# Two choices of 64 tokens to a slot on two halves of TensorE, norm weights as PSUM rows, row copies issued by ACT

## The chip, the cores and the metric

One core of a Trainium2 chip runs the kernel. The metric is the device time of one launch in microseconds. The kernel before took 3645.42 us (median of 3 runs, 3643.37 to 3648.16).

## What is computed

One inference step of a decoder layer: 1024 prompt tokens in one sequence and 32 sample tokens (8 sequences of 4, each with a paged cache of 2048 keys). RMSNorm, one input projection, sparse attention over the 256 best keys beside retention, an output projection, a residual; then a feed-forward part that picks single neurons for each token, and a last RMSNorm. That part takes most of the time. Cut to what matters (everything is float32):

```python
def peer_ffn(x, w_q, sub_keys_1, sub_keys_2, u_emb, v_emb):   # u_emb, v_emb: 16384 rows of 1024
    q = (xb @ w_q).reshape(B, 8, 2, 64)                       # 8 heads
    v1, i1 = top_k(q[:, :, 0] @ sub_keys_1.T, 16)             # 16 of 128 keys, twice
    v2, i2 = top_k(q[:, :, 1] @ sub_keys_2.T, 16)
    sv, si = top_k(all 256 sums v1 + v2, 16)                  # 16 choices to a head: 128 to a token
    eid  = expert numbers of the choices
    gate = softmax(sv)
    hval = einsum('thkd,td->thk', u_emb[eid], xb)             # xb: the normed token
    coef = gate * gelu(hval)
    return einsum('thk,thkd->td', coef, v_emb[eid])
y = rms_norm(h + peer_ffn(rms_norm(h, norm_w), ...), final_norm_w)
```

## The kernel before

The 1024 prompt tokens are 8 tiles of 128 tokens, and the 32 sample tokens a ninth tile (`SAMPLE`, t = 8). The launch first projects all tiles (to some 565 us), and then runs three streams beside each other. **Front(t)** is attention and retention of tile t: scores and top-k on VectorE (line 1439 and 1440 are its rounds), softmax, values. **Back(t)** is the output projection, the residual `h1`, the norm (`norm`, line 1493, into `xn`), the peer queries and the choice of the 128 experts of each token (`top`, `best`, `pick`). **Units(t)** gather and use the experts: a tile has 128 slots, a unit is a pair of slots, 64 units to a tile.

A slot is one choice of each of the 128 tokens. GpSimd gathers 128 rows of 8 KB (u and v of one expert beside each other) into one of the 8 buffers of `ring` (line 1924). VectorE multiplies the u half with the normed tokens in `xn` and sums along the row, one number for each partition (`unit`, line 1577). ScalarE makes gelu of it (line 1834), the coefficient (1837), and a 128 x 128 diagonal matrix `diag` of the coefficients (1844, four buffers). TensorE multiplies that diagonal with the two 512-wide halves of the v half and adds into `yacc`, two PSUM banks that hold the 128 tokens of the tile (`sums`, line 1099). Each finished slot counts up `row_used`; GpSimd waits for it before it gathers into the buffer again (`pool.wait_ge(row_used, n - RING + 1)`), and ScalarE before it writes a `diag` buffer again. A float32 matmul is two records in the trace, so that a unit has 8 matmul records of 512 columns.

The sample tile has 32 tokens with 128 choices each; its rows are spread four choices to a slot over the 128 partitions, and it has 32 slots. For that, three DMAs of the sync engine (SP, line 882) copy `xn` from the first 32 partitions to the others.

The order of all steps is a list that `make_schedule` makes ahead of the launch with costs written in the code: it simulates the two engines P (TensorE) and D (VectorE) and takes the step that can start first, and among those close together the one with the earliest due time. Each engine then runs its steps strictly in the list's order, with semaphore waits. `sums` is priced at 1.75 us a slot there, a gather at `ROW` = 2.62 us. PSUM has four short banks that all short-lived results claim in turn (`claim`, `release`), two long ones, and the two of `yacc`.

Both norms multiply by a weight row. SP loads that row into all 128 partitions of `nw` for each use (`wffn.partition_broadcast(P)`, line 866; `wfin`, line 888), and the last product is written over `nw` and stored from there (line 741). At the end of a tile ScalarE copies `yacc` to `ykeep` (`ycopy`, lines 1849 and 1850), TensorE seeds `yacc` with the next tile's `h1` (`seed`, line 1089), and VectorE makes the last norm (`finish`, line 1585).

## Time and profile before

| | us |
|---|---|
| median of the runs (lowest to highest) | 3645.42 (3643.37 to 3648.16) |
| profiled execution, its span from the first to the last instruction | 3638.6 |
| TensorE matmul busy | 3151.5 (87%) |
| VectorE busy | 2630.1 (72%) |
| ScalarE busy | 1264.1 (35%) |
| GpSimd busy | 1250.0 (34%) |
| gathers of expert rows | 1056, 11.5 median from issue to landing |

The profile is one execution taken by the hardware profiler. Its span ends 6.8 us below the median of the runs; these lie around the span (start and end of the launch). Busy times are of one engine and overlap with those of the others. The share that counts here is that of the 16 DMA engines in a stretch of time, since all gathers run through them. Matmul records overlap each other, so that busy time is less than their count times the mean of one.

### The profile page before, as it was taken

What the parts mean: (1) busy time and instruction counts of PE and PEld (TensorE: products, weight loads), DVE (VectorE), ACT (ScalarE), POOL (GpSimd) and SP (SyncE); (2) the same over time, 40 slices, a digit from 0 to 9 for tenths busy, and PEclk for the clock granted to TensorE, in tenths of its full rate; (3) what the DMA queues carried; (4) which work ended last, traced back from release to release, by engine and by line L of the source; (5) the groups of instructions that cost most, each with busy time, mean ns of one, the idle gap of its engine ahead of it and who ended that gap; (6) DMA issues with size and microseconds to landing.
All of it is one profiled execution on the core that took longest, in us unless ns stands there. A gap on an engine that the chain in (4) does not pass through costs nothing.

```text
span 3638.6 us, 34869 instructions
## 1 busy us (share of the span) xinstructions
PE 3151.5 (87%) x10559; PEld 1700.6 (47%) x10559; DVE 2630.1 (72%) x6430; ACT 1264.1 (35%) x3630; POOL 1250.0 (34%) x1084
## 2 busy tenths in 40 slices
PE   8999996887898789888987899789877869897976
PEld 7878784442354335434543454345433424343421
DVE  5237455869668888889888978998856998443655
ACT  3222112542444326432642264227232323332322
POOL 0000002444344434443454344344332333342442
PEclk9999998999999999999999999999989989998999
DMA  5432326999999999999999999999998788999998
GB/s 197 178 104 73 103 69 282 380 422 421 415 417 421 418 387 419 421 413 392 421 414 383 386 385 421 364 377 405 377 391 312 278 312 327 418 381 364 399 422 342
DMA packets 200523, 1256.38 MB, mean 345 GB/s; under 512 B 25488, under 2 KB 41008, under 8 KB 58608
## 3 DMA queue, kind: packets, MB, share of 16 engines
q0 software_dynamic: 155520, 1128.34, 76.2%
q1 hardware_dynamic: 44816, 125.82, 9.5%
q8 instruction: 85, 1.39, 0.2%
q14 instruction: 102, 0.84, 0.1%
HBM read 1232.69 MB, written 20.72 MB: 344 GB/s over the span
## 4 chain that ended last, share of the span: by engine, by line
PE 46%; DVE 26%; DMA 21%; ACT 4%; issue 2%; POOL 1%; SPq 0%; ACTq 0%; POOLq 0%; DVEq 0%
PE yacc L1099 22%; DMA weights<-in_uv,eid 20%; PE bank L917 11%; DVE weights L1577 10%; DVE kv L1440 5%; DVE tiny L1439 5%; PE bank L1062 3%; PE bank L1036 1%; PE bank L988 1%; PE bank L1012 1%; DVE weights L1284 1%; POOL weights L1924 1%; ACT diag L1844 1%; PE bank L1003 1%; PE bank L1078 1%
## 5 line engine op out<-in xcount | busy, mean ns | idle before, releaser
L1099 PE MATMUL yacc<-weights,diag 128*128 128x512 f32 (+1 forms) x4224 | 1999.6, 622 | 350.1 <-ACT diag L1844 349.2
L1924 POOL DMA_INDIRECT weights<-in_uv,eid x1056 | 1222.1, 1157 | 2242.3 <-PE yacc L1099 1603.1
L1577 DVE CUSTOM_DVE_ANT_0 weights<-weights,xn 128x1024 f32<-128x1024 f32 x1056 | 1272.5, 1224 | 678.5 <-DMA weights<-in_uv,eid 666.1
L1099 PEld LDWEIGHTS yacc<-weights,diag 128*128 128x128 f32 (+1 forms) x4224 | 797.4, 195 | 1437.4 <-issue 895.8
L1834 ACT ACTIVATE gl<-hv 128x2 f32<-128x2 f32 x528 | 107.3, 203 | 1619.4 <-DVE hv L1577 1618.4
L917 PE MATMUL bank<-weights 128*128 128x256 f32 (+2 forms) x1792 | 389.5, 377 | 0.0
L1844 ACT ACTIVATE diag<-main,coef 128x128 f32<-128x128 f32 x1024 | 356.3, 394 | 31.7 <-PE yacc L1099 15.2
L917 PEld LDWEIGHTS bank<-weights 128*128 128x128 f32 (+1 forms) x1792 | 316.1, 184 | 64.2 <-issue 8.6
L1837 ACT ACTIVATE coef<-gl,gate 128x1 f32<-128x1 f32 x1056 | 253.3, 287 | 17.3
L1439 DVE MAX8 tiny<-kv 128x8 f32<-128x384 f32 (+6 forms) x224 | 244.9, 1093 | 2.5
L1440 DVE MATCH_REPLACE8 kv<-tiny,kv 128x384 f32<-128x384 f32 (+6 forms) x224 | 241.6, 1079 | 0.0
L1726 ACT ACTIVATE weights<-bank,rx 128x256 f32<-128x256 f32 (+2 forms) x112 | 51.8, 462 | 340.8 <-PE bank L917 340.8
L1062 PEld LDWEIGHTS bank<-weights 128*128 128x128 f32 x1152 | 137.0, 197 | 16.8 <-issue 12.2
L1036 PE MATMUL bank<-weights 128*128 128x512 f32 (+1 forms) x288 | 134.6, 606 | 7.8 <-DVE h L1485 7.8
L1062 PE MATMUL bank<-weights 128*128 128x128 f32 (+1 forms) x1152 | 138.3, 281 | 3.2 <-ACT weights L1796 3.2
L1510 DVE FIND_INDEX8 weights<-weights 128x8 uint32<-128x128 f32 (+1 forms) x396 | 109.1, 288 | 0.0
L1321 DVE TENSOR_TENSOR diag<-weights 128x32 f32<-128x32 f32 (+6 forms) x80 | 18.1, 226 | 124.5 <-ACT weights L1726 123.5
L1506 DVE MAX8 weights<-weights 128x8 f32<-128x128 f32 (+1 forms) x396 | 96.2, 284 | 2.2 <-ACT weights L1820 0.8
L1036 PEld LDWEIGHTS bank<-weights 128*128 128x128 f32 (+1 forms) x288 | 52.6, 185 | 79.5 <-issue 79.2
L1577 DVE DVE_READ_ACCUMULATOR2_ANT hv<- 128x1 f32 x1056 | 86.2, 82 | 0.0
L988 PEld LDWEIGHTS bank<-kv,mid 128*128 128x128 f32 x576 | 73.8, 192 | 25.8 <-issue 23.8
L1834 ACT ACT_TABLE_LOAD x65 | 83.4, 1283 | 1.1
(245 smaller groups left out, 2210.2 us busy)
## 6 DMA issues: line engine op xcount, KB each, us to landing
weights<-in_w_out SPq DMA_DIRECT2D x72, 512.0 KB, 8.5
weights<-in_w_in SPq DMA_DIRECT2D x26, 1024.0 KB, 5.0
weights<-in_uv,eid POOLq DMA_INDIRECT x1056, 11.5
Hb<-h_scratch SPq DMA_DIRECT2D x7, 1700.0 KB, 10.6
h_scratch<-weights SPq DMA_DIRECT2D x91, 128.0 KB, 1.7
nw<-in_wffn SPq DMA_DIRECT2D x9, 512.0 KB, 8.1
nw<-in_wfin SPq DMA_DIRECT2D x9, 512.0 KB, 14.5
weights<-in_x_p SPq DMA_DIRECT2D x8, 512.0 KB, 3.7
```

Of the source, the lines that this page charges most:

```text
L917: mm = nc.tensor.matmul(b[0:R, 0:w], xT[t][:, k, 0:R], wch[j % 3][:, k * w:(k + 1) * w], start=(k == 0), stop=(k == KC - 1))
L988: mm = nc.tensor.matmul(o[:, g * HD:(g + 1) * HD], mid[:, m % 2, k * P:(k + 1) * P], vall[:, kt, HD * (g % 2):HD * (g % 2) + HD], start=(k ...
L1036: mm = nc.tensor.matmul(b[0:R, :], mixT[:, k, 0:R], wout_sb[i % 4][:, 512 * (k - k2):512 * (k - k2 + 1)], start=(k == 0), stop=(k == KC - 1))
L1062: mm = nc.tensor.matmul(b[:, (h % 4) * R:(h % 4 + 1) * R], wq_sb[:, k, h * P:(h + 1) * P], nT[:, k, 0:R], start=(k == 0), stop=(k == KC - 1))
L1099: mm = nc.tensor.matmul(yacc[0:W, 512 * j:512 * (j + 1)], diag[:, n % 4, 0:W], ring[:, n % RING, D + 512 * j:D + 512 * (j + 1)], start=Fal ...
L1439: link(V.max(tiny[0:R, 40:48], a))
L1440: link(V.match_replace(a, tiny[0:R, 40:48], a, CHOSEN))
L1577: ins = V.tensor_tensor_reduce(u, u, xn[:, t % 2, :], 1.0, 0.0, ALU.mult, ALU.add, hv[:, n % RING:n % RING + 1])
L1834: A.activation(gl[:, c:c + PAIR], hv[:, c:c + PAIR], ACT.Gelu).then_inc(gelu_ready, 1)
L1837: ins = A.activation(coef[:, c + s:c + s + 1], gl[:, c + s:c + s + 1], ACT.Copy, scale=gates[:, PAIR * k + s:PAIR * k + s + 1])
L1844: A.activation(diag[:, n % 4, 0:W], select[:, 0:W], ACT.Copy, scale=coef[:, n % RING:n % RING + 1]).then_inc(diag_ready, 1)
L1924: pool.indirect_dma_start(dst, None, table, bass.IndirectOffsetOnAxis(ap=ids, axis=0)).then_inc(s, 16)
```

## The change

A slot is now two choices of 64 tokens. Slot s serves the token half g = s % 2: partitions 0 to 63 hold one choice of tokens 64 g to 64 g + 63 and partitions 64 to 127 another choice (of a head four further on) of the same tokens. The diagonal matrix becomes 128 x 64 (two stacked 64 x 64 diagonals, the new constant `halves`), and the product of a slot is 64 rows, written to partitions 0 to 63 of `yacc` for an even slot and 64 to 127 for an odd one. `sums` waits for both diagonals of a unit and issues its four matmuls so that two neighbours write to different halves. The number of slots, gathers and bytes gathered stays as it was. `match_keys` writes its scores in the new order, and VectorE's dot needs the normed tokens in it too: a buffer `xp` holds tokens 0 to 63 twice and tokens 64 to 127 twice. It is filled by a new step `pack`, four DMAs from `xn` to `xp` of 256 KB each (of 128 KB for the sample tile), issued by ScalarE's queue after the last dot of the tile before, as `xp` has one buffer; the first dot of a tile waits for them. The three copies of line 882 go.

The norm weights are loaded once as 16 columns of `colw`. Steps `wrow` and `frow` turn them into rows on TensorE (eight matmuls of a broadcast column with the identity, into two short PSUM banks), and `norm` and `finish` read them from there in two halves. `nw` and its 18 loads go. The last product stays in `ykeep` and is stored from there; `ycopy` and the evacuation of the transposed norm (`turn_norm`) wait for the store of an earlier tile. `rotate` has its own scratch of two rows. The planner prices a slot's `sums` at 1.0 in place of 1.75 (as before for the sample tile).

```diff
 # planner (make_schedule, back_steps, claims, freed_later)
+    elif what == "wrow":
+        names += [("wffn", t, j) for j in range(2)]
+    elif what == "frow":
+        names += [("wfin", t, j) for j in range(2)]
...
+    if kind == "wffn":
+        return ("norm", name[1], 0)
+    if kind == "wfin":
+        return ("finish", name[1], 0)
...
     for j in range(CHUNKS):
+        if j == CHUNKS - 1:
+            steps.append(Step("wrow", t, 0, "P", 2.0))
         steps.append(Step("out", t, j, "P", 1.8, 1 if j in (0, 4) else 0, 0.4))
...
-        return max(free, rows_at) + PAIR * ROW
+        return max(free, rows_at, packed[t] - PAIR * ROW) + PAIR * ROW
...
+        t = len(packed)
+        if t in normed and dot == (t, 0):
+            yield "", 0.0, 0.0, "pack"
...
+        elif kind == "pack":
+            t = len(packed)
+            s.append(("pack", t, 0))
+            packed[t] = max(normed[t], clock["D"]) + 4.5
...
-            clock["P"] = start + PAIR * 1.75
+            clock["P"] = start + PAIR * (1.0 if t < TILES else 1.75)
...
+    def column(t, s):
+        return HALF * (s % 2) + s // 2 if t < TILES else s
...
-        nw = sb("nw", [P, D])
-        xn = sb("xn", [P, 2, D])
+        xn = sb("xn", [P, D])
+        xp = sb("xp", [P, 2, D])
-        diag = sb("diag", [P, 4, P])
+        diag = sb("diag", [P, 4, HALF])
+        rt = sb("rt", [P, 2, P])
...
 # sync engine
-                    if t >= 2:
-                        sp.wait_ge(stored, 16 * NSTORE[0])
-                    sp.dma_start(nw[:], wffn.partition_broadcast(P)).then_inc(norm_in, 16)
...
-                elif what == "top" and part == 0 and t == SAMPLE:
-                    sp.wait_ge(xn_ready, t + 1)
-                    for q in range(1, P // NS):
-                        sp.dma_start(xn[NS * q:NS * (q + 1), t % 2, :], xn[0:NS, t % 2, :]).then_inc(packed, 16)
                 elif what == "finish":
-                    if t == SAMPLE:
-                        sp.wait_ge(stored, 16 * NSTORE[0])
-                    else:
-                        sp.wait_ge(xn_ready, t + 2)
-                    sp.dma_start(nw[:], wfin.partition_broadcast(P)).then_inc(norm_in, 16)
-                    sp.wait_ge(y_scaled, t + 1)
-                    store(y_p[t * P:t * P + R, :] if t < TILES else y_s, nw[0:R, :])
+                    copied(sp, ("wfin", t, 1))
+                    sp.dma_start(y_p[t * P:t * P + R, :] if t < TILES else y_s, ykeep[0:R, :]).then_inc(y_out, 16)
...
 # TensorE
+            def weight_rows(t, what, c0):
+                for j in range(2):
+                    b = claim((what, t, j))
+                    for k in range(4):
+                        col = colw[:, c0 + 4 * j + k:c0 + 4 * j + k + 1]
+                        mm = nc.tensor.matmul(b[:, k * P:(k + 1) * P], col.broadcast_to((P, P)), ident, start=True, stop=True)
+                    fill(mm, (what, t, j))
...
             def match_keys(t, n):
-                    for h in (2 * n, 2 * n + 1):
-                        mm = nc.tensor.matmul(b[0:R, (h % 2) * 256:(h % 2 + 1) * 256], mixT[:, h, 0:R], keysT[:, :],
-                                              start=True, stop=True)
+                    for i in (2 * n, 2 * n + 1):
+                        g, hh = i // 4, i % 4
+                        for q in range(2):
+                            mm = nc.tensor.matmul(b[HALF * q:HALF * (q + 1), (i % 2) * 256:(i % 2 + 1) * 256],
+                                                  mixT[:, 4 * q + hh, HALF * g:HALF * (g + 1)], keysT[:, :], start=True, stop=True)
...
             def sums(t, k):
-                W = P if t < TILES else NS
-                for s in range(PAIR * k, PAIR * k + PAIR):
-                    n = SLOTS * t + s
-                    pe.wait_ge(diag_ready, n + 1)
-                    for j in range(2):
-                        mm = nc.tensor.matmul(yacc[0:W, 512 * j:512 * (j + 1)], diag[:, n % 4, 0:W],
+                W = HALF if t < TILES else NS
+                n0 = SLOTS * t + PAIR * k
+                pe.wait_ge(diag_ready, n0 + PAIR)
+                for j in range(2):
+                    for n in range(n0, n0 + PAIR):
+                        p0 = HALF * (n % 2) if t < TILES else 0
+                        mm = nc.tensor.matmul(yacc[p0:p0 + W, 512 * j:512 * (j + 1)], diag[:, n % 4, 0:W],
                                               ring[:, n % RING, D + 512 * j:D + 512 * (j + 1)],
                                               start=False, stop=False, skip_group_check=True)
-                    mm.then_inc(row_used, 1)
+                        if j:
+                            mm.then_inc(row_used, 1)
...
 # VectorE: rotate writes two scratch rows in place of four, with one more wait on itself; norm and finish:
-                dve.wait_ge(norm_in, 16 * norm_no[("resid", t)])
-                V.scalar_tensor_tensor(xn[0:R, t % 2, :], h1[0:R, :], tiny[0:R, 2:3], nw[0:R, :], ALU.mult, ALU.mult).then_inc(xn_ready, 1)
+                if t:
+                    dve.wait_ge(packed, 64 * t)
+                for j in range(2):
+                    b = filled(dve, ("wffn", t, j))
+                    c = slice(512 * j, 512 * (j + 1))
+                    release(V.scalar_tensor_tensor(xn[0:R, c], h1[0:R, c], tiny[0:R, 2:3], b[0:R, :], ALU.mult, ALU.mult), ("wffn", t, j))
...
             def unit(t, k):
-                if t == SAMPLE and k == 0:
-                    dve.wait_ge(packed, 16 * 3)
+                if k == 0:
+                    dve.wait_ge(packed, 64 * (t + 1))
...
-                    ins = V.tensor_tensor_reduce(u, u, xn[:, t % 2, :], 1.0, 0.0, ALU.mult, ALU.add, hv[:, n % RING:n % RING + 1])
+                    ins = V.tensor_tensor_reduce(u, u, xp[:, s % 2 if t < TILES else 0, :], 1.0, 0.0, ALU.mult, ALU.add, hv[:, n % RING:n % RING + 1])
...
 # ScalarE: diag is built 64 wide (select = halves); new:
+            def pack(t, part):
+                copied(act, ("wffn", t, 1))
+                if t:
+                    act.wait_ge(hval_ready, SLOTS * t // PAIR)
+                if t < TILES:
+                    for g in range(2):
+                        for q in range(2):
+                            act.dma_start(xp[HALF * q:HALF * (q + 1), g, :], xn[HALF * g:HALF * (g + 1), :]).then_inc(packed, 16)
+                else:
+                    for q in range(P // NS):
+                        act.dma_start(xp[NS * q:NS * (q + 1), 0, :], xn[0:NS, :]).then_inc(packed, 16)
...
             def ycopy(t, part):
+                if t:
+                    act.wait_ge(y_out, 16 * t)
```

## Rows read from the trace of the kernel before

**Rows 1.** The page: the span, and part 1, busy time of each engine.

```profile
span 3638.6 us, 34869 instructions
...
PE 3151.5 (87%) x10559; PEld 1700.6 (47%) x10559; DVE 2630.1 (72%) x6430; ACT 1264.1 (35%) x3630; POOL 1250.0 (34%) x1084
```

**Rows 2.** The page, part 4: the chain that ended last, by line.

```profile
PE yacc L1099 22%; DMA weights<-in_uv,eid 20%; PE bank L917 11%; DVE weights L1577 10%; DVE kv L1440 5%; DVE tiny L1439 5%; PE bank L1062 3%; PE bank L1036 1%; PE bank L988 1%; PE bank L1012 1%; DVE weights L1284 1%; POOL weights L1924 1%; ACT diag L1844 1%; PE bank L1003 1%; PE bank L1078 1%
```

**Rows 3.** Windows: length; busy (count) of PE, PEld, DVE, ACT, POOL; clock; DMA share; GB/s.

```profile
565.00:650.00 85.00, 50.54 (x142) 26.43 (x142) 60.55 (x138) 26.06 (x72) 30.80 (x26) 0.78 0.77 315
650.00:1300.00 650.00, 557.58 (x1556) 260.82 (x1554) 490.21 (x1095) 265.12 (x765) 290.18 (x249) 0.98 1.01 417
1300.00:2700.00 1400.00, 1242.08 (x3945) 635.73 (x3945) 1203.23 (x2760) 574.09 (x1598) 596.14 (x502) 0.96 0.98 399
2700.00:3100.00 400.00, 325.03 (x1013) 152.29 (x1013) 332.98 (x571) 116.33 (x336) 129.36 (x118) 0.90 0.81 313
3100.00:3600.00 500.00, 414.58 (x1163) 175.36 (x1163) 254.95 (x504) 152.23 (x503) 198.72 (x184) 0.95 0.98 399
```

**Rows 4.** Windows: three stretches with TensorE busy nearly all the time.

```profile
1700.00:1750.00 50.00, 50.00 (x193) 28.76 (x192) 45.40 (x80) 19.13 (x58) 22.77 (x20) 1.00 0.93 370
...
2050.00:2150.00 100.00, 97.23 (x371) 56.91 (x370) 83.59 (x210) 50.63 (x127) 41.08 (x36) 0.97 0.92 357
...
2600.00:2650.00 50.00, 49.11 (x204) 27.82 (x203) 41.15 (x102) 12.92 (x42) 20.94 (x17) 0.97 0.93 356
```

**Rows 5.** Windows: three stretches with VectorE busy nearly all the time.

```profile
2300.00:2350.00 50.00, 36.38 (x74) 15.21 (x75) 48.68 (x82) 11.22 (x40) 15.44 (x14) 0.84 0.86 329
...
2400.00:2450.00 50.00, 44.74 (x200) 28.39 (x199) 48.65 (x82) 13.02 (x45) 17.83 (x16) 0.96 0.87 348
...
2800.00:3000.00 200.00, 154.64 (x455) 73.03 (x454) 197.45 (x286) 57.25 (x176) 62.74 (x57) 0.90 0.79 305
```

**Rows 6.** Timeline of one unit: start, length (us), engine, line, tiles, count.

```profile
2009.66 1.27 DVE L1577 CUSTOM_DVE_ANT_0 weights<-weights,xn 128x1024 f32<-128x1024 f32 x1 [0.56 <-DMA weights<-in_uv,eid]
...
2010.98 0.20 ACT L1834 ACTIVATE gl<-hv 128x2 f32<-128x2 f32 x1 [3.86 <-DVE hv L1577]
...
2011.22 0.48 ACT L1837 ACTIVATE coef<-gl,gate 128x1 f32<-128x1 f32 x2
...
2011.73 0.69 ACT L1844 ACTIVATE diag<-main,coef 128x128 f32<-128x128 f32 x2
...
2012.18 3.70 PE L1099 MATMUL yacc<-weights,diag 128*128 128x512 f32 x8 [1.06 <-ACT diag L1844]
...
2014.44 0.94 POOL L1924 DMA_INDIRECT weights<-in_uv,eid  x1 [2.10 <-PE yacc L1099]
```

**Rows 7.** Timeline: four 32-column matmuls to four quarters of a bank, and the next load.

```profile
2708.90 1.07 PE L1184 MATMUL bank<-mid,spare 128*32 128x512 f32 x8
...
2709.89 0.19 PEld L1099 LDWEIGHTS yacc<-weights,diag 128*128 128x128 f32 x1 [0.84 <-issue]
```

**Rows 8.** Line 882 alone: issues of the sample tile's copies (ns, on SP), and landing.

```profile
L882 SPq DMA_DIRECT2D xn<-xn x3: 528/591/652, 3372.1 to 3373.4; - x3
...
DMA to landing us min/median/max: 7.4/8.3/9.2
```

**Rows 9.** The page, part 6: loads of a norm row; groups by line: 128-column matmuls.

```profile
nw<-in_wffn SPq DMA_DIRECT2D x9, 512.0 KB, 8.1
...
L1003 PE MATMUL bank<-main,spare 128*128 128x128 f32 x288 | 42.3, 274 | 0.0
```

**Rows 10.** Windows: two stretches with TensorE less busy, and the granted clock.

```profile
850.00:900.00 50.00, 35.44 (x77) 13.99 (x78) 48.70 (x96) 13.79 (x50) 22.40 (x19) 1.00 1.01 422
...
3300.00:3350.00 50.00, 32.11 (x78) 12.73 (x76) 16.52 (x30) 10.62 (x40) 11.46 (x12) 0.80 0.84 330
```

**Rows 11.** Timeline: first and last VectorE steps of the last `finish` (18 steps).

```profile
3630.49 1.40 DVE L1302 BATCH_NORM_STATS2 tiny<-weights 32x6 f32<-32x512 f32 x2 [5.91 <-ACT weights L1850]
...
3634.91 1.27 DVE L1585 SCALAR_TENSOR_TENSOR nw<-weights,tiny,nw 32x1024 f32<-32x1024 f32 x1
```

98 lines of the change are left out of this document (60 added, 38 removed).

## The prediction

> **What bounds the kernel now.** I read the page first, then the windows by stage, then the timeline of one unit. The page names TensorE as the busiest engine, 87% of the span [rows 1], and the longest single entry of the chain is the matmuls of `sums`, 22%, with the gathers right behind, 20% [rows 2]. That looks like a TensorE bound. The windows say otherwise: from 650 to 1300 us the DMA engines are busy all the time at 417 GB/s, while TensorE has 92 us of 650 free and VectorE 160 [rows 3]. A gather is 128 rows of 8 KB, 1.049 MB, so at that rate a slot can't take less than 2.51 us, whatever TensorE does. What a cheaper `sums` can win is only the time in which the DMA engines were not full. By stage that is, one minus the share times the length [rows 3]: 565 to 650: 0.23 x 85 = 20 us; 650 to 1300: none; 1300 to 2700: 0.02 x 1400 = 28; 2700 to 3100: 0.19 x 400 = 76; 3100 to 3600: 0.02 x 500 = 10. In all 134 us, 3.7% of the span; the projection ahead of it is not touched. This idle time has two kinds of stretches. In one TensorE is full and VectorE is not: 1700 to 1750, 2050 to 2150, 2600 to 2650 [rows 4]. In the other VectorE is full, 97 to 99%, and TensorE is not: 2300 to 2350, 2400 to 2450, and 2800 to 3000, where the sample tile's top-k runs [rows 5].
>
> **Part 1, `sums` on two halves.** Today a unit is 8 matmul records in 3.70 us [rows 6], so 0.43 us from one to the next (3.70 less the tail of the last, over 8). The prompt tiles have 8 x 64 = 512 units, the sample tile 16 more that stay as they are. Do two matmuls on different columns really run beside each other? The trace has no 64-column case. The nearest row is line 1184: four matmuls of 32 columns to four quarters of a bank, 8 records, in 1.07 us [rows 7], two records' time and not eight. With halves, the unit's 8 records are then 4 waves of 0.43, 1.72 us; if the second half only follows one record behind the first, 5 of them, 2.15. Changing between these and full-width matmuls costs something: behind line 1184 the next weight load sat idle for 0.84 us instead of being loaded ahead [rows 7]. I take 2.0 + 0.4 = 2.4 us for a unit, which saves 1.3 us, 670 us of TensorE over 512 units (bounds: 0.5 to 1.9 us a unit).
>
> *A rule against it.* The Trainium skill ("TensorEngine Tiling (Array Packing)", Tiling Modes) says that a change of the tiling mode drains TensorE. The row of line 1184 agrees with it: the next load came only at the end of its second wave [rows 7]. Without that rule the unit would be 2.0 in place of 2.4 us, and the sum below would not move, as the idle time that it can win is set by the other engines.
>
> What of the 1.3 us lies on the path? Nothing where the DMA engines are full. Of the 134 us I give back: in the TensorE-full stretches of rows 4, 3.5 + 8 + 3.5 = 15 us, all. In the VectorE-full stretches of 1300 to 2700, 7 + 6.5 us [rows 5], a quarter, 3. Of 2800 to 3000, 0.21 x 200 = 42 us at 99% VectorE [rows 5], 4, because VectorE is late next there and its work doesn't shrink. Of the other 34 us in 2700 to 3100 [rows 3], where TensorE and VectorE take turns, half, 17. Of the last stage's 10, half, 5. Of the 20 at the start, a third, 6. Sum: 50 us. Bounds: 15 (rows 4 alone) and 134.
>
> **Part 2, `pack`.** `xn` had two buffers and no wait; now the first dot of each tile waits for four copies that can only be issued after the last dot of the tile before. Eight such changes lie inside the gather stage (tiles 1 to 8). ScalarE works off the last unit, 0.20 + 0.48 + 0.69 = 1.4 us [rows 6], issues four DMAs at 0.59 each, 2.4 us, and they land: 8.3 us for 128 KB each [rows 8]; for twice the bytes I take 10. VectorE stands for 13.8 us, and top-k rounds, the next front's steps and all else in its list stand behind that wait; ScalarE has waited for that dot already in its own last unit, so behind its four issues things wait 2.4 us only. What covers it is the ring: 8 slots are 8 x 2.51 = 20.1 us of transfers, and the copies are 2.5 more. The first gather that needs a dot of the new tile is issued after 13.8 + two dots 2.5 + ScalarE 1.4 + TensorE 2 + GpSimd 0.3 + 0.94 = 21 us [rows 6]. So the cover just ends as the wait ends: I take 2 us for each change, 16 us. Bounds: 0, and 13.8 x 8 = 110 if the cover is gone.
>
> **Part 3, the bytes.** 18 loads of 512 KB [rows 9] and three of 128 KB go, 9.8 MB; eight packs of 1.05 MB and one of half that come, 8.9 MB. At 417 GB/s that is 2 us less; I take 0, as copies inside SBUF may be dearer.
>
> **Part 4, weight rows.** One is 16 records of 128 columns, 42.3 / 288 = 0.15 us each [rows 9], 2.4 us, 18 times 42 us of TensorE that has room. Dearer is that two of the four short banks are held until VectorE has been through its norm, some 5.7 us (3630.49 to 3636.18) [rows 11]: meanwhile the list can hold only two further bank claims of the front, while `sums` claims none and goes on. Bounds: 0 and 18 x 5.7 = 103 us, if nothing else were ready; near the lower end, as the gathers don't wait for the front: 3. The `pack` of tile 0 stands in ScalarE's list while that norm is made, with the evacuations of the projection behind it: 0 to 5.7 us once, 2. It is the one item that hits the projection.
>
> **Part 5, small edits.** The two norm products in halves from PSUM, 17 or 18 more fixed starts of VectorE, 2 us. One more wait in `rotate`, the four half-size `match_keys` products, the 64-wide diagonal: nothing, they lie in stages that TensorE or DMA fills; at most 3 us either way. SP loses the norm loads and the waits ahead of them, and the w_out loads behind can only come earlier: 0. `ycopy` and `turn_norm` wait for stores made a tile earlier: 0.
>
> **The sum.** -50 + 16 + 0 + 3 + 2 + 2 = -27 us on the profiled span of 3638.6 [rows 1], 3611.6, and the 6.8 us around it: 3618 us.
>
> **The rivals.** *A: the whole idle time goes.* The planner, with `sums` at 1.0, draws the fronts forward, VectorE's full stretches spread out, and the DMA engines stay full: 3638.6 - 134 + 23 + 6.8 = 3534. For it: VectorE has a quarter of its time free from 650 to 1300 [rows 3]. Against: from 1300 to 2700 it is 86% busy already [rows 3] and the sample's top-k can't start before the tiles ahead of it are mixed. 0.10.
>
> *B: the pack wait takes the place of the gain, slower.* From 1300 to 3000 VectorE has little left to catch up with [rows 3, 5], and the cover is just as long as the wait. If the ring is drained each time, the price is 110: 3638.6 - 50 + 110 + 7 + 6.8 = 3712. It decides from 43 / 8 = 5.4 us of idle DMA time at each change on, that is, from a landing some 3 to 4 us later than I take. The copies queue among 5 or so gathers in flight, which speaks for it; that a norm row of 512 KB lands in 8.1 us among them [rows 9] speaks against. 0.22.
>
> *C: the halves don't run beside each other.* Then a unit is 3.4 us and the mode changes come on top, TensorE's full stretches grow: 3638.6 + 23 + 15 + 6.8 = 3683. Rows 7 speak against. 0.05.
>
> *D: the clock eats it.* TensorE was granted 0.80, a mix of 1.2 and 2.4 GHz, where it was busy 32 of 50 us; but 1.00 where it was busy 35 of 50 [rows 10]. After the change it would be busy some 2590 - 670 = 1920 of 3035 us, 63%, by the five stages of rows 3. At 0.80 a unit is 2.4 / 0.8 = 3.0 us, and of the 1.3 us saved 0.7 are left: the gain is 27 us, the costs 23, so 3641, no change. 0.13. The Trainium skill's "TensorE: Matmul & The Clock Gate", Part 1, has the clock at half by default and released by activity; the two rows don't settle which it will be.
>
> **How the numbers follow.** The forecast has 0.50. Differences under 0.2%, 7 us, can't be told from none in this kernel. Faster: forecast and A, 0.60; same: D, 0.13; slower: B and C, 0.27. The forecast's own range is 3580 to 3638; the 8 in 10 reach halfway to A and over most of B: 3545 to 3690.
>
> **What would show it.** In the profile after: `sums` with 128*64 records, two starting together, and a unit in some 2.4 us; TensorE busy near 2500 us or below; the DMA share near 1.0 in 1700 to 2700; at each change of tile VectorE waiting for the copies for some 10 us, and the gathers' rate not falling there. I am wrong if a unit is still above 3 us, if the DMA share dips after each pack, or if VectorE's full stretch around the sample's top-k gets longer.

## The result, and the profile after

The changed kernel takes 3714.61 us (median of 4 runs, 3713.03 to 3719.83) beside 3646.79 us for the kernel before on the same chip: ratio 1.0195, interval 1.0181 to 1.0209. It is 68 us slower. I had forecast 3618 us in a range of 3545 to 3690, so both the sign and the range were wrong. The profiled span went from 3638.6 [rows 1] to 3713.5 us, 75 more.

The first view is again the page of the kernel after: its span, the busy time of each engine, and the chain by line, as in rows 1 and 2.

```profile
span 3713.5 us, 35770 instructions
...
PE 2654.9 (71%) x10975; PEld 1267.5 (34%) x10975; DVE 2638.7 (71%) x6448; ACT 1198.2 (32%) x3624; POOL 1212.7 (33%) x1084
...
DMA weights<-in_uv,eid 24%; DVE weights L1624 12%; PE bank L941 11%; PE yacc L1141 9%; DVE kv L1483 5%; DVE tiny L1482 4%; POOL weights L1987 3%; PE bank L1101 2%; DMA xp<-xn 2%; ACT diag L1893 1%; PE bank L1060 1%; ACT coef L1887 1%; ACT L1883 1%; PE bank L1012 1%; DVE tiny L1345 1%
```

TensorE lost 497 us of busy time, 87% to 71%. `sums` fell from 22 to 9% of the chain and the gathers lead it now, with 24%. One line is new there: `xp<-xn`, the row copies, 2%. The engine that looked like the bound was relieved as meant, and the kernel became slower.

Windows of the kernel after, the stages of rows 3, the same columns:

```profile
565.00:650.00 85.00, 45.22 (x192) 26.97 (x192) 45.95 (x109) 22.79 (x59) 21.75 (x20) 0.78 0.67 276
...
650.00:1300.00 650.00, 436.73 (x1586) 153.89 (x1583) 505.02 (x1119) 243.20 (x748) 271.91 (x244) 0.81 0.99 405
1300.00:2700.00 1400.00, 985.58 (x4103) 412.62 (x4101) 1176.05 (x2735) 537.80 (x1575) 558.96 (x494) 0.84 0.97 393
2700.00:3100.00 400.00, 256.37 (x979) 93.08 (x977) 324.21 (x524) 111.18 (x347) 133.43 (x117) 0.80 0.82 316
3100.00:3600.00 500.00, 324.32 (x1255) 123.82 (x1253) 253.00 (x522) 137.79 (x473) 189.03 (x173) 0.80 0.93 375
```

With TensorE 121 us less busy, the stage from 650 to 1300 us, which was full at 417 GB/s [rows 3], moves 405. In the one from 1300 to 2700 TensorE lost 257 us and the rate fell from 399 to 393. The granted clock from 650 us on is 0.80 to 0.84 where it was 0.90 to 0.98. So two suspects stand in this table: something breaks the stream of gathers, and the clock.

Two of the stretches of rows 4 and 5, in the kernel after. It is 49 us behind at the first dot of tile 4 and 63 us at that of tile 6, so the same work lies that much later (2050 to 2150 and 2800 to 3000 before):

```profile
2099.00:2199.00 100.00, 86.65 (x483) 47.28 (x482) 91.59 (x239) 59.78 (x148) 43.67 (x39) 0.97 0.97 393
...
2863.00:3063.00 200.00, 125.80 (x464) 45.60 (x461) 194.50 (x298) 52.78 (x170) 64.24 (x56) 0.76 0.77 298
```

Where TensorE was full, the DMA share rose from 0.92 [rows 4] to 0.97: there the cheaper `sums` gives what it was to give. Where VectorE was full, it still is (194.5 of 200 us), and the share is 0.77, no better than the 0.79 before [rows 5].

**Where the 75 us are.** The records of the dots (L1577 before, L1624 after; 128 to a prompt tile) give the first and the last dot of each tile. The first dot of all came at 576.7 us before and comes at 593.4 after: 17 us lost already. From the last dot of a tile to the first of the next it was 1.3 to 4.0 us before, 17 in all eight changes; now it is 17.7, 16.7, 17.3, 17.1, 15.5, 17.3, 18.0 and 11.8 us, 131 in all: 114 more. The stretches within the tiles became shorter by 56. 17 + 114 - 56 = 75.

The timeline of the kernel after at the change from tile 1 to tile 2 (start, length, engine, line, tiles, count, idle time before it and its releaser):

```profile
1289.70 0.08 DVE L1624 DVE_READ_ACCUMULATOR2_ANT hv<- 128x1 f32 x1
...
1290.63 0.47 ACTq L1902 DMA_DIRECT2D xp<-xn  x1
...
1291.12 1.91 ACTq L1902 DMA_DIRECT2D xp<-xn  x3
...
1306.45 1.22 DVE L1624 CUSTOM_DVE_ANT_0 weights<-weights,xp 128x1024 f32<-128x1024 f32 x1 [11.44 <-issue]
...
1310.25 3.68 PE L1141 MATMUL yacc<-weights,diag 128*64 128x512 f32 x8 [9.40 <-ACT diag L1893]
...
1314.20 0.94 POOL L1987 DMA_INDIRECT weights<-in_uv,eid  x1 [17.85 <-PE yacc L1141]
```

The last dot ends at 1289.78. ScalarE's issues end at 1293.03, the first dot of the new tile starts at 1306.45, 13.4 us later, and GpSimd issues no gather for 17.85 us until a buffer of the ring comes free at 1314.20, 24.4 us after the last dot. What the DMA engines did meanwhile, in windows of the same kernel, first three long ones and then some of 2.5 us (columns as in rows 3):

```profile
1274.80:1289.80 15.00, 8.59 (x24) 1.83 (x24) 14.69 (x27) 3.10 (x12) 6.61 (x7) 0.76 1.01 421
1289.80:1306.40 16.60, 8.35 (x28) 3.90 (x28) 5.04 (x9) 2.36 (x7) 3.59 (x4) 0.78 1.02 337
1306.40:1316.40 10.00, 6.15 (x12) 1.98 (x13) 9.32 (x25) 1.27 (x5) 1.87 (x2) 0.51 0.42 164
...
1289.80:1292.30 2.50, 1.10 (x6) 0.48 (x8) 2.43 (x4) 1.27 (x5) 1.72 (x2) 0.99 1.02 423
...
1302.30:1304.80 2.50, 0.00 (x0) 0.00 (x0) 0.00 (x0) 0.00 (x0) 0.00 (x0) 1.00 1.00 298
...
1309.80:1312.30 2.50, 2.05 (x6) 0.77 (x8) 2.41 (x4) 0.40 (x2) 0.00 (x0) 0.50 0.23 95
1312.30:1314.80 2.50, 2.50 (x5) 0.50 (x2) 2.28 (x7) 0.00 (x0) 0.60 (x1) 0.50 0.02 7
...
1317.30:1319.80 2.50, 2.50 (x8) 1.06 (x7) 2.50 (x5) 0.00 (x0) 0.00 (x0) 1.00 0.98 341
```

At first they are full at 423 GB/s. While all engines stand (1302 to 1305) they are still full, but move only 298. Then the ring has nothing more to load, and from 1309 to 1317 they are nearly idle, down to 7 GB/s. In bytes: in the 16.6 us from 1289.80 to 1306.40 they moved 337 GB/s, in the next ten 164; at the 421 of the 15 us ahead it would have been 11.2 MB, and it was 7.2, of which 1.05 are the copies themselves. That is 5.0 MB of gathers too few, 11.9 us at one change. The next two changes give 11.7 and 11.1 us in the same way. Eight times 11.6 are 93 us.

When the copies land is told by their own records (tile `xp` of the kernel after: the issues, what VectorE's dots waited for with us and times, the time from issue to landing):

```profile
L1902 ACTq DMA_DIRECT2D xp<-xn x32: 468/620/1802, 252.0 to 3231.9; - x32
...
  DMA xp<-xn: 64.8, 4
  issue: 45.7, 4
...
DMA to landing us min/median/max: 3.0/9.7/15.3
```

VectorE stood for 110.5 us in eight waits, 13.8 us each on average, after it had done what its list has ahead of the dot. The median landing, 9.7 us, is near the 10 that I took. But a wait for four copies ends with the slowest, and the longest landing is 15.3 us.

The unit, as in rows 6:

```profile
2041.92 1.22 DVE L1624 CUSTOM_DVE_ANT_0 weights<-weights,xp 128x1024 f32<-128x1024 f32 x1 [1.89 <-DMA weights<-in_uv,eid]
...
2044.77 1.94 PE L1141 MATMUL yacc<-weights,diag 128*64 128x512 f32 x8
```

The eight records take 1.94 us where they took 3.70 [rows 6]. The two halves run beside each other.

### The profile page after: what moved, and what is told of

Same layout as the page of the kernel before. It is cut to its first block, busy times and chain, and to the rows that moved or that the text cites. A ratio compares the mean times of both kernels' runs of the same rounds, so it can differ in the third digit from the quotient of the medians.

```text
span 3713.5 us, 35770 instructions
## 1 busy us (share of the span) xinstructions
PE 2654.9 (71%) x10975; PEld 1267.5 (34%) x10975; DVE 2638.7 (71%) x6448; ACT 1198.2 (32%) x3624; POOL 1212.7 (33%) x1084
## 3 DMA queue, kind: packets, MB, share of 16 engines
q10 hardware_dynamic: 2752, 8.92, 0.9%
## 4 chain that ended last, share of the span: by engine, by line
DVE 29%; PE 28%; DMA 27%; ACT 6%; issue 6%; POOL 3%; ACTq 0%; SPq 0%; DVEq 0%; POOLq 0%
DMA weights<-in_uv,eid 24%; DVE weights L1624 12%; PE bank L941 11%; PE yacc L1141 9%; DVE kv L1483 5%; DVE tiny L1482 4%; POOL weights L1987 3%; PE bank L1101 2%; DMA xp<-xn 2%; ACT diag L1893 1%; PE bank L1060 1%; ACT coef L1887 1%; ACT L1883 1%; PE bank L1012 1%; DVE tiny L1345 1%
## 5 line engine op out<-in xcount | busy, mean ns | idle before, releaser
L1141 PE MATMUL yacc<-weights,diag 128*64 128x512 f32 (+1 forms) x4224 | 1355.1, 763 | 865.3 <-ACT diag L1893 865.0
L1987 POOL DMA_INDIRECT weights<-in_uv,eid x1056 | 1186.2, 1123 | 2311.9 <-PE yacc L1141 1541.3
L1624 DVE CUSTOM_DVE_ANT_0 weights<-weights,xp 128x1024 f32<-128x1024 f32 x1056 | 1271.6, 1224 | 698.4 <-DMA weights<-in_uv,eid 573.1
L1141 PEld LDWEIGHTS yacc<-weights,diag 128*64 128x64 f32 (+1 forms) x4224 | 313.4, 161 | 1730.6 <-ACT diag L1893 1226.4
L1893 ACT ACTIVATE diag<-main,coef 128x64 f32<-128x64 f32 x1024 | 300.3, 340 | 33.5 <-PE yacc L1141 17.0
L1887 ACT ACTIVATE coef<-gl,gate 128x1 f32<-128x1 f32 x1056 | 253.4, 287 | 17.3
L1101 PEld LDWEIGHTS bank<-weights 128*128 128x128 f32 x1152 | 144.9, 208 | 29.0 <-issue 25.4
L1101 PE MATMUL bank<-weights 128*128 128x128 f32 (+1 forms) x1152 | 150.4, 293 | 3.2 <-ACT weights L1845 3.2
L1364 DVE TENSOR_TENSOR rt<-weights 128x32 f32<-128x32 f32 (+6 forms) x80 | 18.1, 226 | 126.5 <-ACT weights L1775 125.5
L1553 DVE MAX8 weights<-weights 128x8 f32<-128x128 f32 (+1 forms) x396 | 96.3, 285 | 11.8 <-ACT weights L1869 10.1
L1012 PE MATMUL bank<-kv,mid 128*128 128x64 f32 x576 | 80.2, 287 | 12.4 <-ACT mid L1833 12.3
L1624 DVE DVE_READ_ACCUMULATOR2_ANT hv<- 128x1 f32 x1056 | 86.3, 82 | 0.0
## 6 DMA issues: line engine op xcount, KB each, us to landing
weights<-in_uv,eid POOLq DMA_INDIRECT x1056, 11.7
```

Source lines behind the costliest of these rows:

```text
L1012: mm = nc.tensor.matmul(o[:, g * HD:(g + 1) * HD], mid[:, m % 2, k * P:(k + 1) * P], vall[:, kt, HD * (g % 2):HD * (g % 2) + HD], start=(k ...
L1101: mm = nc.tensor.matmul(b[:, (h % 4) * R:(h % 4 + 1) * R], wq_sb[:, k, h * P:(h + 1) * P], nT[:, k, 0:R], start=(k == 0), stop=(k == KC - 1))
L1141: mm = nc.tensor.matmul(yacc[p0:p0 + W, 512 * j:512 * (j + 1)], diag[:, n % 4, 0:W], ring[:, n % RING, D + 512 * j:D + 512 * (j + 1)], sta ...
L1624: ins = V.tensor_tensor_reduce(u, u, xp[:, s % 2 if t < TILES else 0, :], 1.0, 0.0, ALU.mult, ALU.add, hv[:, n % RING:n % RING + 1])
L1887: ins = A.activation(coef[:, c + s:c + s + 1], gl[:, c + s:c + s + 1], ACT.Copy, scale=gates[:, g:g + 1])
L1893: A.activation(diag[:, n % 4, 0:W], select[:, 0:W], ACT.Copy, scale=coef[:, n % RING:n % RING + 1]).then_inc(diag_ready, 1)
```

## The experiments

All ratios are against the kernel before, run on the same chip with them.

| kernel | median us | ratio, interval | first dot, us | mean gap at a tile change, us |
|---|---|---|---|---|
| before | 3640 to 3647 | 1 | 576.7 | 2.1 |
| the change | 3714.61 | 1.0195, 1.0181 to 1.0209 | 593.4 | 16.4 |
| no_pack | 3617.46 | 0.9926, 0.9907 to 0.9944 | 594.0 | 2.1 |
| two_xp | 3634.15 | 0.9983, 0.9968 to 0.9997 | 594.8 | 2.1 |
| pack_alone | 3683.47 | 1.0122, 1.0102 to 1.0142 | 579.7 | 11.6 |
| pack0_late | 3705.61 | 1.0179, 1.0158 to 1.0200 | 594.0 | 16.9 |
| pack_by_sp | 3708.95 | 1.0172, 1.0155 to 1.0189 | 594.8 | 15.9 |
| halves_alone | 3606.01 | 0.9912, 0.9898 to 0.9926 | 575.7 | 1.8 |
| rows_alone | 3640.88 | 1.0003, 0.9995 to 1.0012 | 593.9 | 2.2 |
| late_rows | 3625.21 | 0.9963, 0.9950 to 0.9975 | 585.0 | 1.8 |
| filler | 3634.22 | 0.9980, 0.9969 to 0.9991 | 595.0 | 1.9 |
| half_copies | 3610.94 | 0.9903, 0.9887 to 0.9920 | 583.8 | 2.1 |

**no_pack: the change without its copies.**

```diff
-    ins = V.tensor_tensor_reduce(u, u, xp[:, s % 2 if t < TILES else 0, :], ...)
+    ins = V.tensor_tensor_reduce(u, u, xn[:, t % 2, :], ...)
...
-            yield "", 0.0, 0.0, "pack"
```

> The change without its copies: the dots read two buffers of the normed tokens as before, pack and its waits are left out (so a dot meets the tokens in the wrong order; the time is what counts). Halved sums, weight rows and the planner's price stay. If the wait for the copies at each change of tile is what costs (gaps of 17 us in place of 2, eight times, of which the tiles give back some 56 us), and the wait of ScalarE for the first norm most of the 17 us at the start: 3620 to 3660 us. If TensorE's lower clock (0.81 in place of 0.98) is what costs, it stays lower here and most of the loss stays: above 3690.

The dots read the normed tokens in the old order; the work is the same. 3617.46 us, just below the 3620 to 3660 expected. The gaps are gone (2.1 us on average), and so is the whole loss: 92 us by the spans (3713.5 to 3621.4), 97 by the medians. The `pack` step with its wait costs more than all that the change lost. That this is just the time that I had forecast for the change with its copies is chance: Part 1 was 16 us too good (halves_alone, below), and 16 us were charged for `pack`, which isn't in this kernel.

**two_xp: the same copies and bytes, without the wait.** `xp` gets a second pair of buffers (room made by laying small buffers into free parts of others), and the copies of a tile are issued behind the transposes of its norm, a tile ahead of their use.

```diff
-        xp = sb("xp", [P, 2, D])
+        xp = sb("xp", [P, 4, D])
...
-                if t:
-                    act.wait_ge(hval_ready, SLOTS * t // PAIR)
+                if t >= 2:
+                    act.wait_ge(hval_ready, SLOTS * (t - 1) // PAIR)
```

> The whole change with one thing undone: the rows that the dots read have two buffers again, so that the copies are issued when the norm of the tile is done and not after the last dot of the tile before (room is made by placing the normed tokens, the gates and the expert numbers in parts of the weights buffer that are free then). If the wait costs: gaps back to 2 us, 3620 to 3660 us. If the copies cost by their bytes or ScalarE's issues, or TensorE's clock does: above 3690.

3634.15 us, 17 above no_pack by the medians, 21 by the ratios. So of the 97 us the wait was some 80, and the copies as such at most some 17 to 21: two_xp keeps the normed tokens in a part of `weights`, so ScalarE's evacuation of the peer scores waits for the copies here, which it does not in the change. The landing of the same copies here (tile `xp` of two_xp, as above) shows that they are no faster at their longest, only that no dot waits for them any more:

```profile
DMA to landing us min/median/max: 2.9/8.2/15.3
```

What the bytes cost can be read from the page of the kernel after, part 3 (queue: packets, MB, share of 16 engines' span). The gathers are queue 0, the copies queue 10:

```profile
q0 software_dynamic: 155520, 1128.34, 75.2%
...
q10 hardware_dynamic: 2752, 8.92, 0.9%
```

0.9% of 3713.5 us is 33 us of all 16 engines for 8.92 MB. As 0.9 is a rounded figure, the packets' own times are better: 32.2 us, 277 GB/s, 3.8 us for a full set of four copies. For the gathers it is 1128 MB in 2792 us, 404 GB/s. So a byte that goes from SBUF to SBUF held the engines nearly half as long again as a gathered one.

**pack_alone: only the copies, on the kernel before.** Four copies of 128 KB a tile, into one buffer, at the same place; `sums` and the weight rows as they were.

```diff
+                for q in range(P // NS):
+                    src = xn[NS * q:NS * (q + 1), :] if t < TILES else xn[0:NS, :]
+                    act.dma_start(xp[NS * q:NS * (q + 1), :], src).then_inc(packed, 16)
```

> The kernel before with one part of the change alone: one buffer of rows for the dots, filled by four copies of 128 KB (half the change's bytes) that ScalarE issues after the last dot of the tile before. TensorE's work is as before. If the wait costs by itself: gaps of some 15 us, a start some 9 us later, part of it given back in the tiles, 3690 to 3740 us. If the loss needs TensorE's lower clock or the halved sums: 3640 to 3660.

3683.47 us, 43 us slower at half the bytes, with TensorE's work and clock as before. It lies under the 3690 to 3740 expected, as the smaller copies land sooner: 7.3 us in the median, the gap 11.6 on average. 43 us are 5.3 a change, of which 1.9 are the copies' transfer (by the packets 16.7 us for nine tiles). Together with the change this measures the cover, the time for which the ring's transfers hide a gap: a gap of 11.6 us leaves a loss of 3.4 us beside the transfer, one of 16.4 leaves 12.1 - 3.8 = 8.3. As an estimate from these two, each further microsecond of gap costs one, and a gap of some 8 us would have been covered, not one of 13.8.

**pack_by_sp: the same copies issued by the sync engine.** The title of the change, turned back: same place, same buffer, SP's queue.

```diff
+                elif what == "pack":      # in SP's list
+                    copied(sp, ("wffn", t, 1))
+                    if t:
+                        sp.wait_ge(hval_ready, SLOTS * t // PAIR)
...
+                                sp.dma_start(xp[HALF * q:HALF * (q + 1), g, :], xn[HALF * g:HALF * (g + 1), :]).then_inc(packed, 16)
```

> The whole change with its single buffer and its copies at the same place, but issued by the sync engine instead of ScalarE. Theory wait: what costs is that VectorE stands until copies that can only be issued after the last dot have landed, and the issuing engine adds only its wait for ScalarE's last coefficient step and 2.4 us of four issues, both of which another engine has as well; so the gaps stay at 15 to 18 us and the time within 10 us of the change: 3700 to 3720, ratio 1.015 to 1.020. Rival issue: four issues on ScalarE, between the last unit of one tile and the first of the next, are what costs (some 10 us of each gap); then the gaps fall below 10 us and the time below 3660.

3708.95 us, the gaps 15.9 us on average. Its copies (tile `xp` of pack_by_sp):

```profile
L918 SPq DMA_DIRECT2D xp<-xn x32: 467/597/1314, 252.9 to 3222.4; - x32
...
  DMA xp<-xn: 59.8, 4
  issue: 46.6, 4
...
DMA to landing us min/median/max: 3.0/10.4/15.2
```

106 us of waits beside 110, the same landing. Who issues the copies decides nothing here. The Trainium skill ("DMA: Bandwidth & Descriptors", Issuing engines are not separate DMA queues) says that transfers run on the same 16 engines and interleave there, whoever started them, and that a second issuer saves only the issue; the trace agrees, with 15.3 and 15.2 us for the longest landing from the two queues.

**pack0_late: the copies of tile 0 issued later.** A first suspicion for the 17 us at the start: ScalarE stands for the norm of tile 0 before it issues, with the projection's evacuations behind it (Part 4's last item).

```diff
+    ... + [Step("pack", t, 0, "", 0, 1, 0.0)] * (t == 0)
-        if t in normed and dot == (t, 0):
+        if t and t in normed and dot == (t, 0):
```

> The change with the first tile's copies alone moved: they stand in ScalarE's list behind the evacuation of the turned norm, where ScalarE has waited for the norm anyway, and no longer right behind the norm's place in the list. If that wait of 9 us in the projection is a part of the 17 us that the first dot came late: first dot 8 to 10 us earlier and 3703 to 3708 us. If TensorE's weight rows or the rotation make the start late: no change, 3715.

3705.61 us, which is in the first of the two ranges expected, but its interval overlaps that of the change (1.0158 to 1.0200 beside 1.0181 to 1.0209), and the first dot is at 594.0 us, as late as in the change. The 17 us at the start don't come from these issues.

**rows_alone: only the weight rows, on the kernel before.** Its copies for the sample tile are left out, too.

```diff
-                    sp.dma_start(nw[:], wffn.partition_broadcast(P)).then_inc(norm_in, 16)
...
+            steps.append(Step("wrow", t, 0, "P", 2.0))
```

> The kernel before with one other part alone: the norm weight rows by TensorE, no loads of them, the last product kept and stored from its own buffer; full-width sums, the order of choices and the planner's price as before, no copies. If the two PSUM banks held through the first norm are what delays the projection: first dot 15 to 18 us later than before, as in the change. 9.4 MB of loads less at some 420 GB/s give back about 22 us while the DMA engines are full: 3635 to 3642 us in all. If the late start comes from the halves' part of the change: first dot as before and 3615 to 3622.

The first dot comes at 593.9: the 17 us at the start belong to the weight rows. By the last tile the lag is down to 1.2 us, and the time is the same, 1.0003. The 18 loads of 512 KB that go, 9.4 MB, are 23 us at the gathers' 417 GB/s; they can pay for the late start. Why it starts late can be read from the kernel after, in the projection's timeline (TensorE and the norm's product):

```profile
240.70 1.95 PE L1073 MATMUL bank<-main,colw 128*128 128x128 f32 x16
...
250.52 1.41 DVE L1540 SCALAR_TENSOR_TENSOR xn<-h,tiny,bank 128x512 f32<-128x512 f32 x2
251.41 0.66 PE L1027 MATMUL bank<-main,spare 128*128 128x128 f32 x2 [5.64 <-DVE xn L1540]
```

The row is made at 240.70 and used at 250.52; until the product has ended, at 251.93, the row holds two of the four short banks, 11 us, and TensorE stands for 5.64 us until the product's first half lets one go.

**late_rows: two_xp, with the row made later.** The norm is split: first the scalar part, then `wrow`, then the product (`scale`).

```diff
-            steps.append(Step("wrow", t, 0, "P", 2.0))
+    steps += [Step("norm", t, 0, "D", 4.6, 0, 0.3), Step("wrow", t, 0, "P", 2.0, 1, 0.3), Step("scale", t, 0, "D", 1.5, 1, 0.3), ...]
```

> The change with two buffers of rows for the dots (as in two_xp), and the norm in two steps: the weight row is made between the norm's scalar part and its product, so that the two banks are held 2 us and not 6. If the held banks make the late start: first dot 7 to 12 us earlier than in two_xp and 3620 to 3627 us. If not: as two_xp, 3630 to 3638.

3625.21 us; the first dot at 585.0, half of the 17 us back. The same stretch of its timeline:

```profile
241.94 3.62 PE L932 MATMUL bank<-weights 128*128 128x256 f32 x16
...
246.05 3.62 PE L932 MATMUL bank<-weights 128*128 128x256 f32 x16
249.50 1.95 PE L1064 MATMUL bank<-main,colw 128*128 128x128 f32 x16
250.67 1.56 DVE L1534 SCALAR_TENSOR_TENSOR weights<-h,tiny,bank 128x512 f32<-128x512 f32 x2 [0.26 <-PE bank L1064]
```

While VectorE makes the scalar part, TensorE goes on with the projection (L932, twice 3.62 us), and the row is used 1.2 us after it was begun. The projection's own matmuls (L917 before) tell where the lag arises: rows_alone is 1 us late at 223 us of the kernel before, 13 at 284 and 17 at 412; late_rows 0.3, 3 and 6, and 8 at 460. So the stretch of tile 0's norm, 12 us in rows_alone, is down to 3. `rotate`, whose new scratch is in both kernels, had cost at most 1 us by 223. What makes the other 8 us was not settled.

**halves_alone: only the halved `sums`, on the kernel before.** It leaves out the new order of the slots and the copies; TensorE's work in `sums` is that of the change.

```diff
-                W = P if t < TILES else NS
+                W = HALF if t < TILES else NS
...
-            clock["P"] = start + PAIR * 1.75
+            clock["P"] = start + PAIR * (1.0 if t < TILES else 1.75)
```

> The kernel before with one part of the change alone: 64-wide diagonals, the products of a pair on the two halves of the columns, and the planner's price of 1.0; norm rows by DMA, dots from the two buffers of normed tokens, no copies (the choices aren't put in the new order, so what is summed is not right; the time is what counts). If the prediction's first part holds, 50 us are won where the DMA engines were not full: 3590 to 3600 us. If the lower clock that goes with a less busy TensorE takes it back (a unit then takes as long as before): 3630 to 3642, granted clock of the span near 0.85.

3606.01 us, 34 less than before, where Part 1 had 50 and the expectation 3590 to 3600. Its windows, of the stages in rows 3:

```profile
565.00:650.00 85.00, 41.66 (x150) 16.98 (x152) 61.83 (x143) 25.43 (x73) 28.81 (x27) 0.72 0.78 318
...
1300.00:2700.00 1400.00, 996.32 (x4080) 407.97 (x4081) 1183.64 (x2723) 556.87 (x1628) 578.12 (x509) 0.85 0.99 403
2700.00:3100.00 400.00, 252.29 (x951) 94.23 (x949) 344.92 (x591) 109.53 (x347) 138.59 (x123) 0.80 0.85 333
```

From 1300 to 2700 the DMA share went from 0.98 to 0.99; from 2700 to 3100 only from 0.81 to 0.85, with TensorE 73 us less busy. By the first dots of the tiles its lead over the kernel before is 1 us at the start, -1 at tile 2 (1264.2 us before), 25 at tile 5 (2331.4 to 2306.8), back to 17 at tile 6 (2707.2), 30 at tile 7 (3177.7), and 33 at the last dot.

**filler: is it the clock?** no_pack with two more products of zeros in each unit, so that TensorE is busier and its clock higher.

```diff
+                if t < TILES:
+                    for q in range(2):
+                        nc.tensor.matmul(yacc[HALF * q:HALF * (q + 1), 0:512], zeros[:, :], weights[:, 0:512], start=False, stop=False, ...)
```

> The change without its copies (as in no_pack), and two idle products more for each unit, of zeros, ahead of its own and ahead of the wait for its diagonals, so that TensorE stays busier. If the granted clock follows how busy TensorE is: from 0.85 of the span to 0.92 or more, and a unit's records at 0.43 us again. If the low clock costs time: 10 us or more below no_pack's 3617. If TensorE is nowhere late after the change: 3617 to 3635, as the added work wins nothing.

Windows of no_pack, then of filler:

```profile
650.00:1300.00 650.00, 446.39 (x1628) 156.37 (x1630) 522.21 (x1158) 248.54 (x769) 278.01 (x248) 0.82 1.00 412
1300.00:2700.00 1400.00, 1004.00 (x4241) 424.69 (x4237) 1190.14 (x2739) 555.70 (x1625) 582.12 (x512) 0.85 0.98 402
```

```profile
650.00:1300.00 650.00, 505.58 (x2114) 182.23 (x2115) 522.29 (x1161) 248.90 (x772) 277.66 (x248) 0.92 1.00 411
1300.00:2700.00 1400.00, 1142.77 (x5180) 475.57 (x5180) 1184.47 (x2730) 547.70 (x1603) 575.43 (x506) 0.92 0.98 399
```

The clock rises from 0.82 and 0.85 to 0.92, the gathers' rate stays at 411 and falls from 402 to 399, and the time goes up by 17 us. A higher clock isn't worth the work that it takes here. What the same work would take at a higher clock, no run tells.

**half_copies: a version that beats both.** late_rows, where ScalarE writes the two quarters of `xp` that stay on their own partitions, and only the two that change partitions are DMAs.

```diff
+                        q = 1 - g
+                        act.dma_start(xp[HALF * q:HALF * (q + 1), 2 * (t % 2) + g, :], xn[HALF * g:HALF * (g + 1), :]).then_inc(packed, 16)
+                    for g in range(2):
+                        ins = A.activation(xp[HALF * g:HALF * (g + 1), 2 * (t % 2) + g, :], xn[HALF * g:HALF * (g + 1), :], ACT.Copy)
+                    ins.then_inc(packed_here, 1)
```

> late_rows (the whole change, two buffers of xp, copies issued behind the transposes of the norm, the weight row made late) with half of each tile's copies made by ScalarE instead of DMA: the two quarters that stay on their own partitions are written by ScalarE, 64 x 1024 each, and only the two that change partitions are DMAs, 0.52 MB in place of 1.05 MB a tile. Theory bytes: what is left between late_rows and no_pack is the transfer of the copies, 8.9 MB at some 420 GB/s, 21 us; half of it goes, so 10 us below late_rows: 3612 to 3618, ratio 0.991 to 0.993, gaps at the changes of tile still some 2 us. Rival: ScalarE's two extra steps, some 1.2 us each, stand ahead of its unit work and the gathers behind, or the copies' bytes are hidden anyway: 3622 to 3632, no different from late_rows.

3610.94 us beside 3645.07, 34 us less than the kernel before and 104 less than the change. Tile `xp` of half_copies:

```profile
L1901 ACTq DMA_DIRECT2D xp<-weights x16: 468/569/622, 257.8 to 2825.1; - x16
L1903 ACT ACTIVATE xp<-weights x16: 1046/1054/1059, 259.0 to 2826.9; 64x1024 f32<-64x1024 f32 x16
...
DMA to landing us min/median/max: 3.5/7.7/10.4
```

Two ScalarE steps of 1.05 us a tile take the place of half the bytes. late_rows stood at 0.9963; without half of its copies' bytes the kernel is at 0.9903, where halves_alone stood without any of the costs (0.9912), though with the 18 loads of norm rows. It is 1 us under the 3612 to 3618 that the bytes were to give, and far from the 3622 to 3632 of the rival.

## Why the prediction was wrong

**The bound was read rightly.** DMA engines that are full from 650 us on, and TensorE with time to spare: no_pack and halves_alone took 510 and 541 us of busy time from TensorE (3151.5 [rows 1] to 2641.1 and 2610.3) and came out 23 and 34 us faster, and filler put work back without touching the gathers' rate from 650 to 1300.

**Part 1, mechanism right, size too large.** The halves run beside each other, 1.94 us a unit at full clock where I had 2.4; of the 0.4 for the change of mode nothing shows inside the unit. 34 us came instead of 50. By the leads of halves_alone, the stage of 1300 to 2700 (tile 2 to tile 6) gave 18 us, just the 18 that I took. The largest term that was mis-sized is that of 2700 to 3100, the half of 34 us and the 4 beside it, 21: from tile 6 to tile 7 it was 13. VectorE is 86% busy there (345 of 400 us), and full around the sample's top-k as before. The third of the start's 20, 6 us, was nothing (-1 at tile 2), and the last stage's 5 were 3. These are leads of one profiled run; the six runs of halves_alone spread over 18 us, so that single microseconds of them say little.

**Part 2 is the step that failed.** Its wait was 13.8 us from the last dot, and the measured gap is 16.4: the issues ended 3.3 us after the last dot on average (3.8 in the sum), but the slowest of the four copies landed 13.6 us behind them at the seven prompt tiles (8.5 at the sample tile, whose copies are half as large), where I had 10. That a norm row of 512 KB lands in 8.1 us [rows 9] had spoken against a later landing, in rival B. The same list of the kernel before (page, part 6) has the other norm row, of the same size, at nearly twice that:

```profile
nw<-in_wfin SPq DMA_DIRECT2D x9, 512.0 KB, 14.5
```

The tail behind the first dot, two dots, ScalarE, TensorE and GpSimd with the issue itself, was 7.1 us in the sum; it is 8.6 (7.7 to the first gather's issue in six of the eight changes, give or take 0.3, and 0.94), since the first unit ran at half the clock. So in these six the first gather was issued by 25.7 us after the last dot on average, and not by 21.

And the cover was taken at its longest: 8 slots of 2.51 us still to move, and the copies at the same rate, 22.6 us. The copies held the DMA engines for 3.8 us and not 2.5, and the ring had less than eight slots to move. That can be read from the packets between the last dot and the issue of the first gather into a buffer that the new tile freed. In the change from tile 1 to 2, 1289.77 to 1314.20, they were (queue 0 the gathers, queue 10 the copies: packets, MB, share of 16 engines):

```profile
q0 software_dynamic: 843, 6.06, 69.4%
q10 hardware_dynamic: 320, 1.05, 14.7%
```

6.06 MB are 5.8 slots, 14.5 us at 417 GB/s; the rest of the eight had been moved by the last dot. At the other changes it is 4.6 to 6.9 slots, and 8.9 at the one to tile 6, where the first buffer came free 38 us after the last dot and the queue had other gathers too. The stretch shown is 24.4 us, so 9.9 us of it are not filled by gathers. Over all eight changes the same subtraction gives 77 us, of which the copies' own transfer is 3.8 a change, and 74 and 83 us in pack_by_sp and pack0_late, which have the wait too. Without it there are 4 us in no_pack and 8 in two_xp (in the kernel before 25, of which 20 at the change to tile 6). That is most of the 80 us that the wait cost.

"The cover just ends as the wait ends: I take 2 us" became 12. The text had the point from which this decides: a landing 3 to 4 us later than I took, or 5.4 us of idle DMA time a change, in rival B. The landing was 3.6 later, and B's 3712 us is near what came, in part by luck: its terms were 110 for the wait and 50 for the gain, and they were 97 with the copies' bytes and 34. What was wrong was the value between 0 and 110 us: two lengths that came out nearly equal, 21 and 22.6, each with an error of some microseconds to the bad side, were priced near the lower end, where every microsecond of either is lost in full.

**Part 3, 0 taken.** "As copies inside SBUF may be dearer": they are, 277 GB/s against 404, 32 us of the engines for the copies. On the path they were at most some 17 (two_xp against no_pack), and the loads that go can account for the 16 by which rows_alone caught up from its late start. So this part was near 0, by two terms that it didn't have.

**Part 4, 3 + 2 us taken, 17 measured at the start.** The bounds held it (0 to 103), the place was wrong: I charged the bank hold to the gather stage, where "the gathers don't wait for the front", and only `pack` to the projection. But tile 0's norm lies in the projection, where every bank is wanted. The hold was 11 us there, not 5.7, since the row was made well ahead of the scalar part. Pack0_late shows that `pack` of tile 0 was nothing.

**Part 5** is not told apart by any run. Parts 3 to 5 without the copies are what no_pack has over halves_alone; their intervals overlap (0.9907 to 0.9944 and 0.9898 to 0.9926), so that no loss is shown there.

**The rivals.** A is out: even halves_alone, without any of the costs, kept 106 us of idle DMA time by its share in windows of 20 us from first to last dot, beside 124 before. So only 18 of its 33 us are idle time won; for most of the rest, the gathers' packets took 13 us less of the engines in this profile (2755 us for 2768). C is out by the 1.94 us. D is half right: the clock fell, from 0.95 to 0.85 on the mean of the span, where D had 0.80, and TensorE's busy time fell by 497 us, where 512 units shorter by 1.76 would be 901. But filler shows that more clock, bought with more work, wins nothing. At the changes of tile it does lengthen the tail: in seven of eight the first unit took 3.3 to 3.7 us instead of 1.94, at a clock of 0.50 to 0.58 (the row at 1310.25 is one), up to 1.7 us each.

**What I said would show it wrong.** "If the DMA share dips after each pack": it does, to 0.02 behind the one shown.

## What to carry to other kernels

Where a single buffer between tiles makes a wait, measure it against what is still to be moved at that moment, not against the full depth of the ring, and add the refill behind it; if wait and cover come out equal, the price is that of several microseconds at each change, not of none. A second buffer was worth 80 us here. A short-lived result that claims a shared bank should be made just ahead of its use, and the place where banks are scarce is the first tile in the projection rather than the steady state. Copies that stay on their own partitions were cheap here on an engine with free time (1.05 us each), and dear on the DMA engines that set the pace.

## What the runs showed of the hardware

- Two 64-column float32 products on different column halves ran at the same time: the starts of two neighbouring records lie 7 ns apart, the pairs 0.43 us at full clock (0.48 from the first to the second), and eight records take 1.94 us.
- The granted clock fell with TensorE's work, on the mean of the span from 0.954 to 0.847, and rose to 0.913 with filler's added products. Behind the wait at a tile change the unit ran at 0.50, the lower level, after TensorE had stood for 9.4 us (timeline at 1310.25 and window from 1309.80). The Trainium skill ("TensorE: Matmul & The Clock Gate", Part 1) has the lower level as the state to which the clock returns without activity; these rows agree.
- A copy from SBUF to SBUF took nearly 1.5 times as long per byte on the DMA engines as a gather, 277 against 404 GB/s (252 for the same copies in two_xp), and from its issue to its landing up to 15.3 us among gathers in flight.
